# Conditioning products in one or in two column groups of the TensorE array

### Which function is being tuned?

```python
N_MOD = 6
def adaln(cond, w, b):
    m = jax.nn.silu(cond) @ w + b          # w: 1024 x 6144 per layer
    return jnp.split(m[:, None, :], N_MOD, axis=-1)
...
sh1, sc1, g1, sh2, sc2, g2 = adaln(cond, P['ada_w'][layer], P['ada_b'][layer])
h = rms_norm(x, P['norm1_g'][layer]) * (1.0 + sc1) + sh1
# mixer of the layer (RWKV-7 and gated DeltaNet, or mLSTM), x = x + g1 * y, then a gated ConvFFN
```

### What was edited?

The 8 matmuls of a unit go in turn to two groups of 32 columns of the array (partitions 64k and 64k + 32 of the product tile), each group holding the partial sum of four blocks. ScalarE copies 64 partitions instead of 2, and the turning matmuls contract over all 128 partitions with a 0/1 matrix that adds the two partial sums. The product tile and the copied rows are zeroed at the start of both stages, and TensorE raises one more semaphore per unit.

```diff
+                    link(pool.memset(K["fold"][:], 0.0))
+                    for j in range(4):
+                        link(pool.affine_select(out=K["fold"][:], in_=K["fold"][:], compare_op=ALU.not_equal, fill=1.0,
+                                                base=-32 * j, pattern=[[-1, 2]], channel_multiplier=1))
...
     def part(self, k):
-        return slice(64 * k, 64 * k + 2)
+        return slice(64 * k, 64 * k + 64)
 
     def product(self, pe, k, w, n):
 
         pe.wait_ge(self.out[k], n)
+        pe.sem_inc(self.settled, 1)
         for c in range(KD):
-            mm = pe.matmul(self.prod[self.part(k), 0:ADA_U], self.K["cond"][:, c, :], w(c), start=(c == 0), stop=(c == KD - 1))
+            j = 64 * k + 32 * (c % 2)
+            mm = pe.matmul(self.prod[j:j + 2, 0:ADA_U], self.K["cond"][:, c, :], w(c), start=(c < 2), stop=(c >= KD - 2))
         mm.then_inc(self.made[k], 1)
 
     def copy(self, act, k, n):
...
-        act.activation(self.rows[0:2, k, :], self.prod[self.part(k), 0:ADA_U], ACT.Copy).then_inc(self.out[k], 1)
+        act.activation(self.rows[self.part(k), k, :], self.prod[self.part(k), 0:ADA_U], ACT.Copy).then_inc(self.out[k], 1)
 
     def turn(self, pe, k, n, i):
...
-            mm = pe.matmul(self.cols[:, c:c + 2], self.rows[0:2, k, m * P:m * P + P], self.K["ident"][0:2, 0:2],
-                           start=True, stop=True)
+            mm = pe.matmul(self.cols[:, c:c + 2], self.rows[:, k, m * P:m * P + P], self.K["fold"][:], start=True, stop=True)
         mm.then_inc(self.turned[k], 1)
...
-        rows = sbuf(ctx, nc, "ada_rows", [2, 2, ADA_U])
+        rows = sbuf(ctx, nc, "ada_rows", [P, 2, ADA_U])
...
+                    pe.wait_ge(s["ada_zeroed"], 2)
...
+                    dve.memset(rows[:], 0.0).then_inc(s["ada_zeroed"], 1)
+                    dve.memset(prod[:], 0.0).then_inc(s["ada_zeroed"], 1)
```

More of the change, by code:

```diff
@@ L277, in __init__ @@
         self.K, self.prod, self.cols, self.rows = K, prod, cols, rows
+        self.settled = s["ada_settled"]
         self.made, self.out = [s["made0"], s["made1"]], [s["rows0"], s["rows1"]]
@@ L300, in turn @@
             c = 2 * (i * (ADA_U // P) + m)
-            mm = pe.matmul(self.cols[:, c:c + 2], self.rows[0:2, k, m * P:m * P + P], self.K["ident"][0:2, 0:2],
-                           start=True, stop=True)
+            mm = pe.matmul(self.cols[:, c:c + 2], self.rows[:, k, m * P:m * P + P], self.K["fold"][:], start=True, stop=True)
         mm.then_inc(self.turned[k], 1)
-ADA_SEMS = ["made0", "made1", "rows0", "rows1", "turned0", "turned1"]
+ADA_SEMS = ["made0", "made1", "rows0", "rows1", "turned0", "turned1", "ada_zeroed", "ada_settled"]
 def adaln_finish(link, dve, K, tiles, gains):
@@ L1119, in rwkv_prep_phase @@
         aw = sbuf(ctx, nc, "ada_w", [P, 2, KD, ADA_U])
-        arows = sbuf(ctx, nc, "ada_rows", [2, 2, ADA_U])
+        arows = sbuf(ctx, nc, "ada_rows", [P, 2, ADA_U])
         prod = psum(ctx, nc, "ada_prod", [P, 512])
@@ L1265, in _ @@
                 def _(dve):
+                    dve.memset(arows[:], 0.0).then_inc(s["ada_zeroed"], 1)
+                    dve.memset(prod[:], 0.0).then_inc(s["ada_zeroed"], 1)
                     dve.memset(reset[:], 1.0).then_inc(s["ready"], 1)
@@ L3431, in trunk_kernel @@
             "order": keep("order", P, 2, 2, P),
+            "fold": keep("fold", P, 2),
             "PT": keep("PT", P, PT_COLS), "taps": keep("taps", P, AB_T, 3), "cond": keep("cond", P, KD, 2),
```

### Where does the old version spend its time?

One profiled execution on the slowest core, in us unless ns is written; L12 is line 12 of the kernel. 1 busy time (PEld: TensorE's weight loads), 2 busy tenths in 40 slices (PEclk: granted clock), 3 DMA queues, 4 the chain that ended last, 5 costly groups with the idle time before them and its releaser, 6 DMA issues. The chain is left out here.

```text
span 4508.2 us, 85476 instructions
## 1 busy us (share of the span) xinstructions
PE 3921.2 (87%) x34561; PEld 3565.6 (79%) x34561; DVE 2178.5 (48%) x3722; ACT 1014.5 (23%) x1709; POOL 886.7 (20%) x710
## 2 busy tenths in 40 slices
PE   5999888377777788598999999799986889999998
PEld 3999533266666677398999999799875889999998
DVE  2433345343333355546564565622076566546555
ACT  3100233422222343503110010211154031001001
POOL 2222000000000342021212222122123212222221
PEclk8999889698889799799999999999998899999999
DMA  4222477411211222401111111122232111111111
GB/s 139 80 90 90 149 258 244 175 45 45 59 45 45 75 83 58 155 28 47 38 45 44 37 40 44 30 91 80 83 101 94 38 38 37 47 42 36 46 47 63
DMA packets 418935, 341.30 MB, mean 76 GB/s; under 512 B 62452, under 2 KB 398509, under 8 KB 416109
## 3 DMA queue, kind: packets, MB, share of 16 engines
q1 hardware_dynamic: 407137, 268.05, 19.7%
q0 software_dynamic: 10384, 60.98, 3.4%
q10 hardware_dynamic: 1152, 8.39, 0.5%
HBM read 260.87 MB, written 76.33 MB: 75 GB/s over the span
## 5 line engine op out<-in xcount | busy, mean ns | idle before, releaser
L91 POOL TENSOR_TENSOR ffn_w_lower<-ffn_w,ffn_w_upper 128x1024 fp32r<-128x1024 f32 x164 | 393.3, 2398 | 1358.3 <-DVE ffn_w_upper L86 1358.3
L923 DVE SCALAR_TENSOR_TENSOR rstd<-u_tile,ffn_taps,rstd 128x945 f32<-128x945 f32 (+3 forms) x440 | 490.4, 1114 | 85.3 <-ACT rstd L870 71.3
L99 PE MATMUL ffn_ps<-HU,ffn_w_upper 128*128 128x384 f32 x2112 | 481.9, 335 | 28.7 <-DVE ffn_w_lower L91 25.7
L99 PE MATMUL ffn_ps<-HL,ffn_w_upper 128*128 128x384 f32 x2112 | 481.2, 335 | 0.0
L99 PE MATMUL ffn_ps<-HU,ffn_w_lower 128*128 128x384 f32 x2112 | 480.4, 335 | 0.0
L99 PEld LDWEIGHTS ffn_ps<-HU,ffn_w_upper 128*128 128x128 f32 x2112 | 377.1, 188 | 31.5 <-issue 28.8
L99 PEld LDWEIGHTS ffn_ps<-HL,ffn_w_upper 128*128 128x128 f32 x2112 | 378.0, 189 | 0.0
L99 PEld LDWEIGHTS ffn_ps<-HU,ffn_w_lower 128*128 128x128 f32 x2112 | 377.6, 188 | 0.0
L99 PE MATMUL ffn_out_ps<-g_upper,ffn_w_upper 128*128 128x384 f32 x1056 | 355.6, 337 | 22.9 <-DVE g_lower L91 14.4
L99 PE MATMUL ffn_out_ps<-g_lower,ffn_w_upper 128*128 128x384 f32 x1056 | 354.5, 336 | 0.0
L99 PE MATMUL ffn_out_ps<-g_upper,ffn_w_lower 128*128 128x384 f32 x1056 | 354.3, 336 | 0.0
(11 more groups left out here) (467 smaller groups left out, 6319.1 us busy)
## 6 DMA issues: line engine op xcount, KB each, us to landing
ffn_w<-in_ffn_w_in_dram SPq DMA_DIRECT2D x88, 512.0 KB
ada_w<-in_ada_w_dram SPq DMA_DIRECT2D x40, 1024.0 KB, 5.5
rwkv_units<-unit_rows POOLq DMA_DIRECT2D x8, 2304.0 KB, 9.1
un<-rwkv_units SPq DMA_DIRECT2D x36, 512.0 KB, 3.4
z_even<-z_tile POOLq DMA_DIRECT2D x31, 576.0 KB, 3.1
in_w<-in_ab_w_in_dram SPq DMA_DIRECT2D x31, 512.0 KB
gun<-gdn_units SPq DMA_DIRECT2D x72, 192.0 KB, 3.5
z_odd<-z_tile POOLq DMA_DIRECT2D x24, 576.0 KB, 4.9
```

Source lines behind the costliest of these rows:

```text
L91: return eng.tensor_tensor(out.bitcast(F32R), x, up, ALU.subtract)
L99: mm = pe.matmul(o, w(a).bitcast(F32R), r.bitcast(F32R), start=(first and n == 0), stop=(last and n == 2))
L923: dve.scalar_tensor_tensor(out=o, in0=i, scalar=tp[:, t:t + 1], in1=o, op0=ALU.mult, op1=ALU.add).then_inc(s["conv"] if n < NCONV else s[" ...
```

### How fast was the old version?

| What | Value |
|---|---|
| Time, median of 3 runs | 4504.29 us (4496.99 to 4508.58) |
| Time of the profiled execution | 4509.82 us |
| Span of the profiled execution | 4508.2 us |
| TensorE matmul busy | 3921.2 us (87%) |
| VectorE busy | 2178.5 us (48%) |
| ScalarE busy | 1014.5 us (23%) |
| Norm stage's product matmuls start and end | 53.0 to 89 us |
| RWKV preparation's product matmuls start and end | 533 to 791 us |

### Faster or slower?

Change in run time: -1.0%.

The kernel takes 4460.26 us (median of 4, 4455.08 to 4462.92) where the kernel before takes 4506.43 us (median of 4, 4496.99 to 4518.28). The ratio is 0.9895 with a 95% interval of 0.9869 to 0.9921, so it is faster by about 46 us, 1% of the time. The profiled executions differ by a little more: 4509.82 us before, 4458.67 us after, spans 4508.2 and 4457.1 us.

A forecast was written before the change was run, and what follows sets the result against it. The prediction took the conditioning products to bound the norm stage and the RWKV preparation; gains of 10 and 24 us less 1 us of added work gave 33 us, so 4471 us, range 4452 to 4494 us, with 0.80 for faster.

The forecast's parts named there:

- A unit of about 2.0 us: Conditioning products: with alternating column groups about nine steps of 0.226 us remain of sixteen, 1.6 us saved per unit of 3.62 us.
- The norm stage gains about 10 us: Norm stage before the first projection: eight units, one or two waiting for squares, so 6.5 x 1.6 = about 10 us.
- The preparation gains 6 us per iteration: RWKV preparation: ten units save 16 us per iteration in principle, VectorE's chain allows less; 6 us taken, 24 in four.
- The two waits that were to shrink: RWKV preparation, one iteration: VectorE's 10.73 us for the bonus matmul and ScalarE's 8.36 us before a copy ahead of the decays.
- Weight transfers take part of it back: RWKV preparation: weight transfers reduce the saving; a product already ended a 1.02 us wait on weights, DMA engines 0.75 busy.
- About 1 us for the zero fills and the folding matrix: The two zero fills and the folding matrix add perhaps 1 us in all that is exposed; the turning keeps its matmul count.
- The rival that alternating would expose each weight load: Groups don't overlap; some 0.1 us exposed for each of 768 records, half on the path, near 4545 us; slower given 0.05.

### Why was the prediction right?

The forecast was 4471 us (4452 to 4494) and faster; 4460.26 us was measured, 46 us less than before, where the forecast had 33 us.

The main cause is the overlap of matmuls in two groups of 32 columns, and it is worth about 31 of the 46 us. The 16 records of a unit (the 8 matmuls of one product) took 3.62 us in one group and 1.90 us in two; with the products sent back to one group and all else of the change kept, the kernel took 4492.31 us in place of 4460.26 us. With two running sums in the same group of columns a unit still took 3.62 us, so it is the columns and not the second sum. The Trainium skill's page "TensorE: Matmul & The Clock Gate", Part 3 (Packing small matmuls — row/col tiling), says that matmuls at different tile positions run at the same time in the array, and gives 2.38 times for three column tiles; the trace agrees, with 3.62/1.90 = 1.91 times for two.

Point by point:

- A unit of about 2.0 us, because the second record of a block overlaps the first of the next and nine steps remain of sixteen: 1.90 us at the higher clock. The overlap is right, the count is not: the records start in eight pairs, 0.216 us from pair to pair, so eight steps remain.
- The norm stage gains about 10 us: its end moved from 95.38 to 84.04 us, 11.3 us. Right.
- The preparation gains 6 us per iteration, 24 us in four, though ten units save 16 us of TensorE each time: the iterations fell by 9.6, 6.3, 7.4 and 4.5 us, 27.8 us in all; against the kernel with the products back in one group it is 24.9 us. Right in size; traces without the second group scatter by some 6 us to either side in this stage. The two waits that were to shrink did: VectorE's for the bonus matmul, which stands behind the last product, went from 45.4 to 32.0 us over the four iterations, and ScalarE's before the copy ahead of the decays from 8.36 to 4.32 us in the second one.
- Weight transfers take part of it back: right, and shown. TensorE's matmuls waited 31.8 us for weights in the preparation, 20.0 us before; with half of the bytes per unit the preparation took 223.69 us in place of 243.39 us.
- What that point didn't have is the clock. In the preparation its granted share was 0.77 in the mean, against 0.89 with all products in one group and all else kept. A product at the lower level (1.2 GHz) takes 3.58 us in two groups, so it gains nothing there over one at the higher level (2.4 GHz) before. The 40 products took 161 us of TensorE's time with one group and 102 us with two, where 40 at 1.90 us would take 76 us; and TensorE's other matmuls in the stage took 94 us in place of 80 us.
- About 1 us for the zero fills and the folding matrix: not far off. In the five traces with the fills the first product waits for them and starts at 53.8 to 54.8 us, in the three without at 52.4 to 53.1 us.

For the two stages the sum was sound: 33 us forecast, about 31 us by the runs that undo the overlap alone. What it lacked, and what makes it 13 us short, is that something outside the two stages would move. The two scans that follow the preparation, untouched by the change, were 12.8 us shorter in the trace. With the products in one group the kernel was still faster than before by a ratio of 0.9963 (0.9948 to 0.9978), and the two scans took 1023.2 to 1026.5 us in three traces without the change's extra TensorE and VectorE instructions and 1009.5 to 1015.2 us in five with them. In those five TensorE's idle time in the first scan is 137.6 to 141.7 us, in the three 151.7 to 152.6 us: waits before two groups of matmuls of the scan's loop that no semaphore explains are gone (13.4 us in one group before, 2.1 us after; 7.0 us in the other, none after), while those before a third grew (17.4 to 31.0 us). These waits come with the loading of instructions: every one over 0.5 us ended 1.1 to 1.9 us after a packet of 16 KB had landed on the profile's instruction queue, in all eight traces. The Trainium skill's page "Advanced Engine Details and Errata", section ISA Cache, describes a cache for the engines' instructions with lines of 16 KB; the packets here have that size. That the loop's place in TensorE's program is what the extra instructions moved is argued from this, not shown; and the extra instructions alone, timed, gave 0.9986 (0.9968 to 1.0004), which doesn't exclude no effect on the whole.

The rival that alternating would expose each weight load and end near 4545 us didn't come about: a unit's 16 loads and matmuls together take 1.90 us.

### What carries over to other kernels?

Where a product has few stationary columns and a long contraction (here 2 columns and 8 blocks), sending neighbouring blocks to different column groups and adding the partial sums afterwards can nearly halve its time on TensorE, here from 3.62 to 1.90 us; a second sum in the same group does nothing. What that is worth to the kernel is read from the waits on the product, not from its busy time: in the preparation the products took 59 us less of TensorE's time, the other matmuls 15 us more at a lower granted clock, and the stage became 25 us shorter, with 13 us more of waiting for weights (31.8 against 18.6 us), all against the kernel with one group. And when a change adds instructions, compare the stages behind it too: part of a gain of one per cent may come from an untouched loop, which an undo that keeps the extra instructions will show.

### What did the hardware show that was not expected?

- Matmul records in two column groups start in pairs, some 0.007 us apart, and the next pair 0.216 us later; with one group, or two sums in one group, no record of the products in the preparation started less than 0.21 us behind the one before it.
- With the products shortened the granted clock fell (0.84 to 0.70 in the first iteration of the preparation, 0.90 to 0.72 in the second), and a product at the lower clock in two groups takes 3.58 us, next to the 3.62 us of one group at the higher clock.
- Instructions are loaded while a loop runs, 102 or 103 packets of 16 KB in the RWKV scan, and TensorE's longer waits that no semaphore explains, 85 to 99 us of that scan, all end within 2 us of one's landing. A few tens of instructions ahead of the loop moved these waits within it, and the two scans behind took 8 to 17 us less in the traces of the five kernels that had them.
- The same scan in two executions of the unchanged kernel took 600.0 and 590.9 us, with equal idle time of TensorE and granted clocks of 0.88 and 0.90: a single profile carries some 10 us of scatter in this stage.
